# Order of scores, softmax steps and side copies in a sixteen-head attention loop

**Trace summary.** The page is one execution under the profiler, slowest core; times in us unless marked ns, Lnnn a source line. Parts: engine busy times, 40 slices in busy tenths (PEclk is TensorE's granted clock), DMA queues, the critical chain, the costliest instruction groups (busy, mean ns, idle before and its releaser), DMA issues.

```text
span 2796.7 us, 35539 instructions
## 1 busy us (share of the span) xinstructions
PE 2398.3 (86%) x14316; PEld 1444.7 (52%) x14316; DVE 1178.3 (42%) x2283; ACT 471.3 (17%) x906; POOL 202.6 (7%) x265
## 2 busy tenths in 40 slices
PE   6998998899999998999898877767799898876776
PEld 4454556468568545686574332322486844332232
DVE  3145736567777754776324111111367551111111
ACT  1032213111011013210102000000233420000001
POOL 3112101110000110100200000000100010000000
PEclk9999999899999999999899998988899999998898
DMA  8566659355545522555735999999833077999997
GB/s 275 206 243 235 239 194 375 123 189 180 203 151 181 199 91 91 177 161 184 258 127 218 403 418 417 419 412 417 302 127 105 1 304 325 414 415 414 415 421 303
DMA packets 265469, 722.42 MB, mean 258 GB/s; under 512 B 15312, under 2 KB 149104, under 8 KB 211952
## 3 DMA queue, kind: packets, MB, share of 16 engines
q1 hardware_dynamic: 252352, 692.10, 65.2%
q0 software_dynamic: 12976, 28.31, 3.1%
HBM read 719.17 MB, written 1.18 MB: 258 GB/s over the span
## 4 chain that ended last, share of the span: by engine, by line
PE 63%; issue 16%; DMA 12%; DVE 5%; ACT 2%; SPq 1%; POOL 0%; DVEq 0%; ACTq 0%
PE ps L1042 13%; PE ps L959 10%; DMA ring<-in_moe_w_up 9%; PE ps L1129 7%; PE ps L984 6%; PE ps L1641 6%; PE ps L1226 4%; PE ps L1208 3%; PE ps L1180 3%; DMA ring<-in_ada_w 2%; PE ps L1759 2%; SPq L599 1%; PE ps L995 1%; PE ps L1556 1%; ACT hT L1886 1%
## 5 line engine op out<-in xcount | busy, mean ns | idle before, releaser
L1641 PE MATMUL ps<-arena 128*32 128x512 f32 x1536 | 281.6, 711 | 153.8 <-DMA ring<-in_moe_w_up 150.0
L959 PE MATMUL ps<-ring,hT 128*128 128x512 f32 x640 | 290.4, 610 | 15.8 <-ACT hT L1886 11.8
L1641 PE MATMUL ps<-ring,arena 128*32 128x512 f32 x512 | 280.9, 712 | 0.0
L1641 PEld LDWEIGHTS ps<-arena 128*32 128x32 f32 x1536 | 71.9, 127 | 338.4 <-issue 233.8
L959 PEld LDWEIGHTS ps<-ring,hT 128*128 128x128 f32 x640 | 122.7, 196 | 163.8 <-issue 145.9
L3160 DVE TENSOR_TENSOR arena<-ps,arena 128x256 f32<-128x256 f32 x32 | 13.6, 424 | 428.8 <-ACT arena L2271 428.8
L984 PE MATMUL ps<-hT,ring 128*128 128x256 f32 x768 | 172.3, 386 | 2.5 <-ACT hT L1886 1.5
L984 PEld LDWEIGHTS ps<-hT,ring 128*128 128x128 f32 x768 | 148.2, 194 | 24.3 <-ACT hT L1886 2.3
L1668 PE MATMUL ps<-ring,arena 128*32 128x512 f32 x1024 | 127.9, 643 | 22.2 <-ACT arena L2275 22.2
L1629 PEld LDWEIGHTS ps<-arena,hT 128*128 128x128 f32 x1024 | 124.1, 198 | 35.8 <-issue 32.0
L1629 PE MATMUL ps<-arena,hT 128*128 128x128 f32 x1024 | 125.7, 282 | 19.5 <-issue 16.1
(11 more groups left out here) (562 smaller groups left out, 3475.3 us busy)
## 6 DMA issues: line engine op xcount, KB each, us to landing
ring<-in_moe_w_down SPq DMA_DIRECT2D x128, 1024.0 KB, 15.9
ring<-in_ada_w SPq DMA_DIRECT2D x48, 2048.0 KB, 12.5
arena<-in_moe_w_gate SPq DMA_DIRECT2D x96, 1024.0 KB, 11.7
arena<-in_moe_w_up SPq DMA_DIRECT2D x96, 1024.0 KB, 9.9
ring<-in_ffn_w_in SPq DMA_DIRECT2D x66, 1024.0 KB, 7.7
ring<-in_ffn_w_out SPq DMA_DIRECT2D x33, 1024.0 KB, 4.8
ring<-in_moe_w_gate SPq DMA_DIRECT2D x32, 1024.0 KB, 15.6
ring<-in_moe_w_up SPq DMA_DIRECT2D x32, 1024.0 KB, 17.7
```

The costliest lines, as they stand in the source:

```text
L959: m = pe.matmul(o3, lhsT_of(k), ring[:, a:a + 2, k * EH:(k + 1) * EH], start=start and k == 0, stop=stop and k == KC - 1)
L1641: m = pe.matmul(ps[a * CAP:(a + 1) * CAP, 6, :].rearrange("p (u c) -> p u c", u=2), x_slots[:, k, a * CAP:(a + 1) * CAP], slot_pair(gate_s ...
```

**Old kernel.**

- median of 3 runs: 2799.23 us
- lowest, highest: 2798.67, 2802.77 us
- the profiled execution: its own time: 2798.67 us
- its span in the trace: 2796.7 us
- busy share: TensorE, weight loads, VectorE, ScalarE: 86%, 52%, 42%, 17%
- granted TensorE clock, mean: 0.944 of full speed
- the attention loop in the trace, first scores to last weighted sum: 1058.5 to 1121.1 us

**Computes.**

```python
def attend(q, k, v):
    s = jnp.einsum('bqhgd,bkhd->bhgqk', q, k).astype(jnp.float32)
    p = jax.nn.softmax(s, axis=-1).astype(v.dtype)
    return jnp.einsum('bhgqk,bkhd->bqhgd', p, v)

def mixer_c(h_ctx, h_lat, w_qkv, qk_g, w_out, ang, need_ctx):
    ...
    q_c, k_c, v_c = prep(h_ctx, False)
    q_l, k_l, v_l = prep(h_lat, True)
    k_all = jnp.concatenate([k_c, k_l], axis=1)
    v_all = jnp.concatenate([v_c, v_l], axis=1)
    y_lat = blocked_attention(q_l, k_all, v_all) @ w_out
    ...
```

**Modification.** In TensorE's program the scores of step i+2 move from ahead of the transposes of step i to behind them (and behind the turning of the second query block in step 5). In ScalarE's program the exponential of step i+1 is written at the start of step i, where that of step i+2 was written at its end; the sequence of its instructions is the same. In VectorE's program the maximum of step i+1 is written at the start of step i, where that of step i+2 stood behind the scaling of step i and ahead of the side work: the side work now comes before that maximum. The two copies move from step 9 to step 8.

```diff
--- before.py
+++ after.py
@@ -1505,16 +1505,16 @@
             scores(0)
             scores(1)
             for i in range(N_AT):
-                if i == 6:
-                    pe.wait_ge(tp_evacuated, q1_turned)
-                if i + 2 < N_AT:
-                    scores(i + 2)
                 pe.wait_ge(sem("at_prob"), i + 1)
                 transposes([prob[:, i % 2, s * P:(s + 1) * P] for s in range(4)])
                 prob_turned[i] = n.tp
                 if i == 5:
                     queries_turned(1)
                     q1_turned = n.tp
+                if i == 6:
+                    pe.wait_ge(tp_evacuated, q1_turned)
+                if i + 2 < N_AT:
+                    scores(i + 2)
                 if i >= 1:
                     weighted(i - 1)
                 if i in (10, 12):
@@ -2203,14 +2203,13 @@
                                           bias=smax[:, i % 2, 1:2], accum_out=smax[:, i % 2, 2:3]), sem("at_exp"))
 
             exp_of(0)
-            exp_of(1)
             for i in range(16):
+                if i + 1 < 16:
+                    exp_of(i + 1)
                 evacuate(probT[:, i % 2, :, :])
                 if i == 5:
                     for half in range(2):
                         evacuate(qT[:, 4 * half:4 * half + 4, P:2 * P])
-                if i + 2 < 16:
-                    exp_of(i + 2)
             n.block += 2
             update_and_norm((n.block - 1, n.block))
             mlp()
@@ -3014,14 +3013,13 @@
                 tell(V.tensor_scalar(sm[:, 1:2], sm[:, 0:1], -float(P) ** -0.5, None, ALU.mult), sem("at_max"))
 
             max_of(0)
-            max_of(1)
             for i in range(16):
                 sm = smax[:, i % 2, :]
+                if i + 1 < 16:
+                    max_of(i + 1)
                 dve.wait_ge(sem("at_exp"), N_HEAD_ROOTS + i + 1)
                 do(V.reciprocal(sm[:, 3:4], sm[:, 2:3]))
                 tell(V.tensor_scalar(prob[:, i % 2, :], prob[:, i % 2, :], sm[:, 3:4], None, ALU.mult), sem("at_prob"))
-                if i + 2 < 16:
-                    max_of(i + 2)
                 if i == 0:
                     head_scaled(q[1], 8, 5)
                 elif i == 1:
@@ -3030,7 +3028,7 @@
                     do(rotated(qr[1], q[1], 8, 1, 0))
                 elif i == 3:
                     tell(rotated(qr[1], q[1], 8, 1, 1), sem("at_q_ready"))
-                elif i == 9:
+                elif i == 8:
                     dve.wait_ge(sem("at_out"), 8)
                     for b in range(2):
                         tell(V.tensor_copy(hT[:, 4 * b:4 * b + 4, SEQ:SEQ + P], ps[:, b, :].rearrange("p (h t) -> p h t", h=4)), sem("at_outT"))
```

**Outcome.** New time over old: 1.0053, so slower.

The changed kernel is slower: ratio 1.0053 to the kernel before on the same chips, 95% interval 1.0036 to 1.0070. With the 2805.16 us that the kernel before took in these comparisons (median of 13 runs) this is +14.9 us (10 to 20). The changed kernel's own median is 2824.35 us (13 runs). The three runs shown ahead of the prediction, median 2799.23 us, lie at the low end of the kernel before: 23 further runs of it, taken with the experiments, have a median of 2807.89 us. Over all 36 runs of each kernel the medians are 2806.29 and 2819.94 us, 13.7 us apart. So differences are taken from ratios here, and from one stage of the trace.

A forecast was written before the change was run, and what follows sets the result against it. A loop over TensorE and VectorE was to set about 3.3 us a head; terms -0.6, +1.7, +0.9, +2.1, +3.4, -0.3, +0.8, +1.3, +0.45 gave +9.8 us, carried to the end: 2809 us, range 2803 to 2815.

The forecast's parts named there:

- The loop and its length: Attention over latents: transposes, scores, maximum and scaling form a cycle of about 3.3 us a head, 1.1 above before.
- The steps from the transposes of step 4 to those of step 8: Attention heads 5 to 8: head 5 loses 1.7 us, head 6 0.9, heads 7 and 8 2.1.
- VectorE's and ScalarE's rewritten loops: Attention heads: ScalarE's order and VectorE's order of maxima and scalings stay unchanged; no size of their own.
- The early steps: Attention heads 1 to 4: nothing lost, VectorE's query work fills the time of the scores, about -0.6 us.
- The copies: Attention head 9: 1.42 us of copies precede maximum 10 and wait for head 7's weighted sum, adding 3.4 us.
- From the scaling of step 9 to the end of the loop: Late attention: head 10 returns 0.3 us; head 12's scores add 0.8, heads 11 and 12 1.3, last scores 0.45.
- The strongest way to the other side: Later stages give the delay back, leaving the early 0.6 us: 2798.6 us; faster 0.03, within 0.2% 0.14.

**Why the prediction was right in direction and mechanism, and too low in size.**

**The main cause.** The attention loop, from its first scores to the start of its two last copies, took 62.8 us before and 76.5 us changed. Moving score product i+2 behind the transposes of step i closes a loop over two engines: transposes i, scores i+2, row maximum i+2, scaling i+1, transposes i+1. A step cannot be shorter than their sum, 3.28 us in the changed kernel's trace, where it was 2.19 us and TensorE was 97% busy. With TensorE's order alone put back the loop took 64.6 us and the kernel's time was that of before (ratio 1.0004, interval 0.9987 to 1.0021); with TensorE's new order alone put into the kernel before the loop took 84.6 us and the kernel was slower by a ratio of 1.0067 (1.0041 to 1.0093). Of the 13.7 us lost in the loop, 4.4 came back when TensorE was kept busy with extra products, so that its clock did not fall, and 2.3 are a stall by the two copies, which went away with the copies back in step 9. The 7.0 us that are left, a difference and not a run, are the longer steps themselves. The look-ahead of two steps is still written in the program, but it no longer hides anything: the scores are issued early by index and late by place.

**The loop and its length.** The forecast was "about 3.3 us a head", from 0.42 us of transposes, 1.24 from scores to maximum, 1.61 for maximum and scaling, and 0.06 of handoffs. It held at 3.28 us in the steady steps, and again in the three other kernels with that order. The steps from the transposes of step 4 to those of step 8 were forecast to lose 4.7 us together and lost 4.5. The lesson is in how it was found: not from busy shares, but by writing the order on each engine as one sequence and asking which element of the new order needs one that stands behind it on another engine. The Trainium skill, "TensorE: Matmul & The Clock Gate", section "Step-by-step: what each phase is for", says that matmuls stay in program order and only weight loads are pulled ahead; the trace agrees: the bank of the scores of step 9 was free from 1089.67 us on, the end of the exponential of step 7, but their products came only behind those of the transposes, which waited until 1092.85; the scores' weight loads started at 1093.23, while the transposes' products (0.66 us from 1092.85) still ran.

**VectorE's and ScalarE's rewritten loops.** The forecast said that the sequence of ScalarE's instructions and that of maxima and scalings on VectorE stays the same, and that only the side work and the copies move. That held: with TensorE's order put back and the rewritten loops of VectorE and ScalarE kept, the steps ahead of the copies took 2.19 us again, and the loop 64.6 us against 62.8.

**The early steps.** The forecast was a gain of 0.6 us up to step 4, as the side work now fills the time of the scores. In the changed kernel the scaling of step 4 started 2.0 us later than before, counted from the first scores. This term failed, by 2.6 us, and the clock is why: TensorE had stood idle for 3.86 us before the first transposes (the scores that used to break this wait had moved behind it), and then steps 0 and 1 ran at a granted clock of 0.54, with 1.91 us for a pair of score products that takes 1.02 at the full clock. With extra products in the idle time those steps took 3.27 and 3.28 us instead of 4.58 each, and the scaling of step 4 started 0.6 us earlier than before, the forecast gain. That the gain came out is in part luck, as the kernel before had itself lost time to the low clock there:

```profile
1064.30:1075.30 11.00, 7.93 (x36) 5.04 (x35) 9.24 (x19) 4.09 (x9) 0.00 (x0) 0.84 0.68 216
...
1069.44 1.91 PE L1494 MATMUL ps<-arena 128*128 128x512 f32 x2
...
1071.46 0.69 DVE L3013 TENSOR_REDUCE arena<-ps 128x1 f32<-128x512 f32 x1 [0.72 <-PE ps L1494]
```

Its granted clock was 0.84 over this stretch, one pair of score products took 1.91 us, and VectorE waited 0.72 us for it, less than the 0.89 us by which that pair exceeds 1.02. So the trace of before already showed what a wait of TensorE can cost behind it.

**The copies.** The forecast was +3.4 us for the copies put ahead of maximum 10, where they wait for the weighted sum of head 7. Measured: the step with the copies took 5.61 us where it took 2.19 before, +3.4. What was left out is what follows: TensorE was idle for 3.21 us there, and the next two steps, with a clock of 0.61, took 4.59 and 3.79 us instead of 3.28. With the copies back in step 9 the loop was 4.2 us shorter: 2.3 for the stall and 1.9 for the clock. From the scaling of step 9 to the end of the loop the forecast had 2.25 us more than before; kept busy, the kernel lost 2.0 there.

**The step that failed: the clock was left constant.** The forecast took its TensorE durations from a stretch at full clock and summed to +9.8 us, while the same sum said that TensorE would idle in every step. The clock came up only as a way to less loss. The changed kernel lost 13.7 us in the loop, 3.9 more. Kept busy, it lost 9.3, so the clock's share is 4.4 us and the other terms together came out 0.5 us below the forecast. The Trainium skill, "TensorE: Matmul & The Clock Gate", section "What's actually happening", has it that the low clock is the default state and that activity releases it; by that rule slower steps could cost twice, once by the wait and once by the clock behind it, and the runs agree: 0.54 and 0.61 after idle stretches, 1.00 with the idle time filled. Idle time by itself was not enough: the steady steps left TensorE's products idle for 0.87 us each and kept 1.00.

**The starting point.** The predicted time was 2799.2 us plus 9.8, with 2815 us as the upper bound. The changed kernel's median was 2824.35 us, outside. Of the 15.4 us between it and 2809, 5.1 are the size of the effect (+14.9 by the ratio against +9.8), and of these the 3.9 us missing in the loop are explained by the clock. The rest is the base and the scatter of the runs: the three runs that the forecast rested on were at the low end of a kernel whose median was 2805.16 us over 13 runs and 2807.89 over 23 more. On the base of 2799.2 us the measured effect gives 2814.1 us, inside the range; so the clock made the effect larger than forecast, and the base put the time outside of the range. The spans outside the loop scatter from 2733.9 to 2743.5 us over six kernels, whatever the loop does. Why they scatter was not tried.

**Nothing was given back.** The strongest way to the other side was that later stages, waiting for weights or at a varying clock, absorb the delay. The changed kernel lost 13.7 us in the loop and 14.9 (10 to 20) in all, so no stage behind it is seen to take the delay up; an amount below the 3.6 us between 13.7 and the lower bound of 10 would not show.

**What to carry to other kernels.**

When an issue order changes, write out one period of each engine's sequence and look for a cycle that passes through two engines; its length is the sum of its members, and a step is as long as the longest such cycle, whatever the look-ahead by index says. If the new cycle leaves TensorE idle, the durations read at full clock are a lower bound: price the stretch behind each long wait once more at the low clock. And side work on the engine that takes the maxima is free only where that engine waits: put it between the last operation that the other engine needs and the next one that it must wait for.

**What the runs showed of the hardware that was not expected.**

Extra TensorE work made a stage faster: 17 score products (34 matmul instructions) whose result nobody reads shortened the loop from 76.5 to 72.0 us; the granted clock was 1.00 in the stretches that had 0.54 and 0.61 without them. In one case the low clock also showed only some time behind the idle stretch: with TensorE's order put back and the copies in step 8, the products went idle for 2.35 us, the transposes right after still took 0.66 us, and the scores behind them 1.92 us where the full clock has 1.02. In the changed kernel, after 3.21 us idle, the transposes themselves were already slow, 1.11 us.
